# A decoder layer on eight cores: residual by an identity product, layer norms by quarters in PSUM, last chunks in pieces

**Trace summary.** One profiled execution on the slowest core, in us unless ns is written; L12 is line 12 of the kernel. 1 busy time (PEld: TensorE's weight loads), 2 busy tenths in 40 slices (PEclk: granted clock), 3 DMA queues, 4 the chain that ended last, 5 costly groups with the idle time before them and its releaser, 6 DMA issues.

```text
span 341.0 us, 5193 instructions; the slowest of 8 cores (335.9 to 341.0 us)
## 1 busy us (share of the span) xinstructions
PE 313.9 (92%) x1886; PEld 269.7 (79%) x1886; DVE 229.3 (67%) x302; ACT 192.8 (57%) x291; POOL 183.8 (54%) x101
## 2 busy tenths in 40 slices
PE   6999998989996999979999997897999999899991
PEld 6788998878895999869889996675886788688870
DVE  2661577564487623375676456568899999999756
ACT  4565756638624514465454456556777677777650
POOL 3975442723752754785502719752477477477600
PEclk9999999979999999999999999999999999999998
DMA  6996630125560573143302685997799999999901
GB/s 181 329 321 223 185 124 3 60 63 105 171 159 1 146 102 120 68 133 118 123 2 62 188 270 187 312 314 279 269 274 314 318 326 336 338 334 328 299 5 62
DMA packets 18914, 64.37 MB, mean 189 GB/s; under 512 B 2496, under 2 KB 2496, under 8 KB 18888
## 3 DMA queue, kind: packets, MB, share of 16 engines
q1 hardware_dynamic: 18888, 64.03, 60.3%
HBM read 63.46 MB, written 0.56 MB: 188 GB/s over the span
## 4 chain that ended last, share of the span: by engine, by line
PE 37%; DVE 18%; issue 15%; ACT 12%; DMA 11%; POOL 5%; SPq 1%; DVEq 0%; ACTq 0%; POOLq 0%
PE ps L1035 10%; PE ps L1037 10%; PE ps L1036 10%; DVE x_t L866 4%; DMA raw_late<-w_down 3%; DMA raw<-w_gu 3%; DMA raw<-w_down 3%; PE ps L1057 3%; DMA x_raw<-xt 2%; ACT w_hi L689 2%; ACT x_t L689 2%; PE ps L1190 2%; DVE k_parts L881 2%; ACT k_parts L703 2%; DVE pt_parts L984 2%
## 5 line engine op out<-in xcount | busy, mean ns | idle before, releaser
L654 POOL TENSOR_TENSOR w_lo<-raw,w_hi 128x1024 fp32r<-128x1024 f32 (+1 forms) x27 | 67.6, 2513 | 49.0 <-ACT w_hi L689 49.0
L1035 PE MATMUL ps<-w_hi,x_t 128*128 128x256 f32 (+1 forms) x192 | 54.6, 284 | 0.3 <-DVE v_parts L903 0.3
L1037 PE MATMUL ps<-w_hi,x_t 128*128 128x256 f32 (+1 forms) x192 | 54.0, 281 | 0.0
L1036 PE MATMUL ps<-w_lo,x_t 128*128 128x256 f32 (+1 forms) x192 | 53.9, 281 | 0.0
L866 DVE TENSOR_TENSOR x_t<-raw,x_t 128x1024 fp32r<-128x1024 f32 x23 | 42.8, 1870 | 8.2 <-ACT x_t L689 8.1
L689 ACT ACTIVATE w_hi<-raw 128x1024 fp32r<-128x1024 f32 (+1 forms) x36 | 37.6, 1055 | 12.7 <-PE ps L1037 7.0
L1035 PE MATMUL ps<-x_t,w_hi 128*128 128x512 f32 x96 | 39.6, 413 | 0.7 <-DVE x_t L866 0.6
L1037 PE MATMUL ps<-x_t,w_lo 128*128 128x512 f32 x96 | 37.7, 393 | 0.0
L1036 PE MATMUL ps<-x_t,w_hi 128*128 128x512 f32 x96 | 37.7, 393 | 0.0
L1035 PEld LDWEIGHTS ps<-w_hi,x_t 128*128 128x128 f32 x192 | 36.3, 189 | 0.6 <-DVE v_parts L903 0.4
L1036 PEld LDWEIGHTS ps<-w_lo,x_t 128*128 128x128 f32 x192 | 36.2, 189 | 0.1
(11 more groups left out here) (134 smaller groups left out, 764.1 us busy)
## 6 DMA issues: line engine op xcount, KB each, us to landing
raw<-w_gu SPq DMA_DIRECT2D x22, 512.0 KB, 8.5
raw_late<-w_gu SPq DMA_DIRECT2D x22, 512.0 KB, 9.0
raw<-w_feat SPq DMA_DIRECT2D x16, 512.0 KB, 3.9
raw<-w_down SPq DMA_DIRECT2D x14, 512.0 KB, 8.2
raw<-w_out SPq DMA_DIRECT2D x8, 512.0 KB, 4.9
raw_late<-w_down SPq DMA_DIRECT2D x8, 512.0 KB, 8.6
x_raw<-xt SPq DMA_DIRECT2D x5, 512.0 KB, 11.1
raw<-w_v SPq DMA_DIRECT2D x4, 512.0 KB, 3.9
```

Of the source, the lines that this page charges most:

```text
L654: pool.tensor_tensor(lo, raw, hi.bitcast(F32), ALU.subtract).then_inc(lo_pool, 1)
L1035: pe.matmul(dst, w[0], v[0], start=first, stop=False)
L1036: pe.matmul(dst, w[0], v[1], start=False, stop=False)
L1037: return pe.matmul(dst, w[1], v[0], start=False, stop=last)
```

**Old kernel.**

- median of 3 runs: 343.51 us
- the profiled execution, its time and its span: 342.76 us, 341.0 us
- TensorE matmuls busy: 313.9 us (92%)
- VectorE busy: 229.3 us (67%)
- ScalarE busy: 192.8 us (57%)
- GpSimd busy: 183.8 us (54%)
- read from HBM: 63.46 MB, 188 GB/s over the span
- chain that ended last: PE 37%, DVE 18%, issue 15%, ACT 12%, DMA 11%

**Reference program.**

```python
def hybrid_mixer(x, ...):             # 12 attention heads and a short gated convolution, width 1024
    proj = x @ w_in
    ...
    mixed = jnp.concatenate([out_a, out_b, out_c, out_d], axis=-1)
    return mixed @ w_out

def swiglu_ffn(x, w_gate, w_up, w_down):
    return (jax.nn.silu(x @ w_gate) * (x @ w_up)) @ w_down

x = layer_norm(DN_ALPHA * x + hybrid_mixer(x, ...), ln1_g, ln1_b)
x = layer_norm(DN_ALPHA * x + swiglu_ffn(x, w_gate, w_up, w_down), ln2_g, ln2_b)
```

**Patch.**

- The residual row block `x_own` becomes a unit of the weight ring (`xo`). It is scaled by ALPHA while it is split into hi and lo, and two products with an identity matrix open the output projection's sums. VectorE's add of the residual in the first layer norm is gone.
- Sums of both projections now stand in three pieces of 512, 256 and 256 columns, in three PSUM banks. The last two chunks of the output projection and the last four of the down projection run piece by piece.
- Layer norms centre and scale by quarters of 256 columns, from PSUM. Of the first, the first two quarters are transposed ahead of the gate products, the other two between them; a quarter's low part is taken behind the next quarter's scaling. Of the second, ScalarE and GpSimd do the last quarter.
- ScalarE's load of the Silu table moves from ahead of its four `x1` copies to behind them. The down products of chunks 16 to 21 all follow the last gate products.

```diff
-WARM_START, WARM_LN = 44, 56
+WARM_START, WARM_LN, WARM_TURN = 44, 34, 8
...
-    s += [("o", 6), ("o", 7), ("ln1",)]
+    s += [("o_last", piece) for piece in range(PIECES)] + [("ln1",)]
     for g in range(GROUPS):
         s.append(("gu", g, 0))
         if g:
             s += [("ht", g - 1)]
         s += [("gu", g, part) for part in range(1, 4)]
         s += [("silu", g)]
-        if g:
-            s.append(("down", 2 * g - 2))
-            if g == GROUPS - 1:
-                s.append(("ht", g))
-            s.append(("down", 2 * g - 1))
-    s += [("down", 2 * GROUPS - 2), ("down", 2 * GROUPS - 1), ("ln2",)]
+        if 0 < g < GROUPS - 2:
+            s += [("down", 2 * g - 2), ("down", 2 * g - 1)]
+    s += [("down", c) for c in range(2 * GROUPS - 6, 2 * GROUPS - 4)] + [("ht", GROUPS - 1)]
+    s += [("down_last", piece) for piece in range(PIECES)] + [("ln2",)]
     return s
 
 
+PIECES = 3
+COLS = [slice(0, HALF), slice(HALF, HALF + GW), slice(HALF + GW, D)]
...
-    units += [("wo", j) for j in range(KC)]
+    units += [("xo",)] + [("wo", j) for j in range(KC)]
     for g in range(GROUPS):
         units += [("gu", g, part) for part in range(4)]
-        if g:
+        if 0 < g < GROUPS - 2:
             units += [("wd", 2 * g - 2), ("wd", 2 * g - 1)]
-    units += [("wd", 2 * GROUPS - 2), ("wd", 2 * GROUPS - 1)]
+    units += [("wd", c) for c in range(2 * GROUPS - 6, 2 * GROUPS)]
...
+Y_BANKS = [3, 4, 7]
...
+                elif what == "ln2":
+
+                    cols = slice(3 * GW, D)
+                    pool.wait_ge(rows_loaded[1], 32)
+                    pool.wait_ge(last_scaled, 1)
+                    pool.tensor_tensor(y[:, cols], y[:, cols], ln_rows[:, 2, cols], ALU.mult).then_inc(last_step, 1)
+                    pool.wait_ge(last_step, 1)
+                    pool.tensor_tensor(y[:, cols], y[:, cols], ln_rows[:, 3, cols], ALU.add).then_inc(last_done, 1)
...
-                    act.activation(hi, raw, ACT.Copy).then_inc(hi_ready, 1)
+                    act.activation(hi, raw, ACT.Copy, scale=ALPHA if UNITS[n] == ("xo",) else 1.0)\
+                       .then_inc(hi_ready, 1)
...
+                        for part in range(4):
+                            act.wait_ge(x1_turned, part + 1)
+                            act.activation(act_hi[:, 2 * part:2 * part + 2, :],
+                                           ps[:, X1_BANKS[part], 0:GW].rearrange("p (k n) -> p k n", k=2), ACT.Copy)\
+                               .then_inc(x1_hi, 1)
 
                         act.activation(table_t[:, :], eps_t[:, :], ACT.Silu)
-                    for part in range(4) if n == 0 else ():
-                        act.wait_ge(x1_turned, part + 1)
-                        act.activation(act_hi[:, 2 * part:2 * part + 2, :],
-                                       ps[:, X1_BANK + part, 0:GW].rearrange("p (k n) -> p k n", k=2), ACT.Copy)\
-                           .then_inc(x1_hi, 1)
+                    else:
+
+                        act.wait_ge(shift_ready, 1)
+                        act.activation(y[:, 3 * GW:D], bank_piece(Y_BANKS, 2), ACT.Identity, bias=shift[:, 0:1],
+                                       scale=std[:, 1:2]).then_inc(last_scaled, 1)
+                        act.wait_ge(last_done, 1)
+                        act.dma_start(out[:, 3 * GW:D], y[:, 3 * GW:D]).then_inc(stored, 16)
...
-            def layer_norm(n, banks, ready):
-
-                g, b = ln_rows[:, 2 * n, :], ln_rows[:, 2 * n + 1, :]
-                halves = [slice(half * HALF, (half + 1) * HALF) for half in range(2)]
-                if n == 0:
-                    dve.wait_ge(own_loaded, 16)
-                dve.wait_ge(rows_loaded[n], 32)
-                for half, cols in enumerate(halves):
-                    dve.wait_ge(done, ready[half])
-                    dve.scalar_tensor_tensor(out=y[:, cols], in0=y[:, cols], scalar=ALPHA,
-                                             in1=ps[:, banks[half], :], op0=ALU.mult, op1=ALU.add)\
-                       .then_inc(y_added, 1)
-                    dve.wait_ge(y_added, 2 * n + half + 1)
-                    op = dve.bn_stats(stats[:, half, :], y[:, cols])
+            def statistics(n, banks, what):
+
+                for piece, cols in enumerate(COLS):
+                    total = bank_piece(banks, piece)
+                    dve.wait_ge(done, DONE[what, piece])
+                    if n:
+                        dve.scalar_tensor_tensor(out=total, in0=y[:, cols], scalar=ALPHA, in1=total,
+                                                 op0=ALU.mult, op1=ALU.add).then_inc(y_added, 1)
+                        dve.wait_ge(y_added, piece + 1)
+                    op = dve.bn_stats(stats[:, piece, :], total)
                 chain(op)
                 dve.bn_aggr(mv[:, :], stats[:, :, :]).then_inc(ln_stats, 1)
                 dve.wait_ge(ln_stats, n + 1)
-                for half, cols in enumerate(halves):
-                    dve.scalar_tensor_tensor(out=y[:, cols], in0=y[:, cols], scalar=mv[:, 0:1], in1=g[:, cols],
-                                             op0=ALU.subtract, op1=ALU.mult).then_inc(y_centred, 1)
-                    if half == 0:
-                        dve.wait_ge(ln_std, n + 1)
-                        chain(dve.reciprocal(std[:, 1:2], std[:, 0:1]))
-                    dve.wait_ge(y_centred, 2 * n + half + 1)
-
-                    parts = 2 - n
-                    for part in range(parts):
-                        at = slice(cols.start + part * HALF // parts, cols.start + (part + 1) * HALF // parts)
-                        dve.scalar_tensor_tensor(out=y[:, at], in0=y[:, at], scalar=std[:, 1:2], in1=b[:, at],
-                                                 op0=ALU.mult, op1=ALU.add).then_inc(ln_done, 1)
+                dve.wait_ge(rows_loaded[n], 32)
+
+            def inverse(n):
+
+                dve.wait_ge(ln_std, n + 1)
+                dve.reciprocal(std[:, 1:2], std[:, 0:1]).then_inc(std_inverse, 1)
+                dve.wait_ge(std_inverse, n + 1)
+
+            def quarter_bank(banks, quarter):
+
+                piece, at = (0, quarter * GW) if quarter < 2 else (quarter - 1, 0)
+                return ps[:, banks[piece], at:at + GW]
+
+            def centre(n, banks, quarter):
+
+                bank = quarter_bank(banks, quarter)
+                cols = slice(quarter * GW, (quarter + 1) * GW)
+                dve.scalar_tensor_tensor(out=bank, in0=bank, scalar=mv[:, 0:1], in1=ln_rows[:, 2 * n, cols],
+                                         op0=ALU.subtract, op1=ALU.mult).then_inc(y_centred, 1)
+
+            def scale(n, banks, quarter):
+
+                cols = slice(quarter * GW, (quarter + 1) * GW)
+                dve.wait_ge(y_centred, 4 * n + quarter + 1)
+                dve.scalar_tensor_tensor(out=y[:, cols], in0=quarter_bank(banks, quarter), scalar=std[:, 1:2],
+                                         in1=ln_rows[:, 2 * n + 1, cols],
+                                         op0=ALU.mult, op1=ALU.add).then_inc(ln_done, 1)
+
+            def x1_low(part):
+
+                at = (slice(None), slice(2 * part, 2 * part + 2), slice(None))
+                dve.wait_ge(x1_hi, part + 1)
+                dve.tensor_tensor(act_lo[at], ps[:, X1_BANKS[part], 0:GW].rearrange("p (k n) -> p k n", k=2),
+                                  act_hi[at].bitcast(F32), ALU.subtract).then_inc(x1_lo, 1)
...
+                    if UNITS[n] == ("xo",):
+                        op = dve.scalar_tensor_tensor(out=lo, in0=raw, scalar=ALPHA, in1=hi.bitcast(F32),
+                                                      op0=ALU.mult, op1=ALU.subtract)
+                    else:
+                        op = dve.tensor_tensor(lo, raw, hi.bitcast(F32), ALU.subtract)
+                    op.then_inc(lo_dve, 1)
...
+                    statistics(0, O_BANKS, "o_last")
+                    for quarter in range(4):
+                        centre(0, O_BANKS, quarter)
+                        if quarter == 0:
+                            inverse(0)
+                        scale(0, O_BANKS, quarter)
+                        if quarter:
+                            x1_low(quarter - 1)
+                    x1_low(3)
...
+                    statistics(1, Y_BANKS, "down_last")
+                    for quarter in range(3):
+                        centre(1, Y_BANKS, quarter)
+                        if quarter == 0:
+                            inverse(1)
+                            dve.tensor_scalar(shift[:, :], mv[:, 0:1], std[:, 1:2], -1.0, ALU.mult, ALU.mult)\
+                               .then_inc(shift_ready, 1)
+                        scale(1, Y_BANKS, quarter)
...
+            def turn_x1(part):
+
+                pe.wait_ge(ln_done, part + 1)
+                for j in range(2):
+                    k = 2 * part + j
+                    op = pe.transpose(ps[:, X1_BANKS[part], j * P:(j + 1) * P], y[:, k * P:(k + 1) * P], ident[:, :])
```

(94 more changed lines are left out.)

35 lines of the change are left out of this document (16 added, 19 removed).

**Outcome.** The edit cost 1.7% of the run time.

The changed kernel takes 356.09 us (median of 6 runs, 349.19 to 368.13) against 346.67 us for the kernel before on the same chip (343.13 to 354.41). The ratio of the two is 1.0172, with a 95% interval of 1.0119 to 1.0225: the change made the kernel 1.7% slower.

What follows compares the result with a forecast made beforehand. The prediction held the feed-forward part bound by its weight feed. It summed 0.3 (first norm) + 0.7 (tail) + 2.0 (second norm) - 0.8 (residual) = 2.2 us faster: 341.3 us, range 338.3 to 344.0.

Steps and rivals of the forecast that it cites:

- The residual as one more unit of the weight ring: Ahead of and in the output projection: the residual's split and some 0.9 us of identity products, 0.8 us counted as added.
- The first gate product: First layer norm: without the add and with work by quarters, TensorE's first gate product comes 3.3 us earlier.
- a later weight feed: Behind the first norm: ScalarE's first split near 237, feed up to 2 us later, so 0.3 of 3.3 us gained.
- The tail: End of the down projection: four chunks kept back shorten TensorE's rest after the last weight lands; 0.7 us saved.
- The second norm: Second layer norm: 0.7 us from a 256-wide last piece, 1.3 from quarters shared with ScalarE and GpSimd; 2.0 saved together.
- The 256-column pieces: TensorE's products in both projections: 256-column pieces should cost nothing beyond their columns.
- a late feed and delayed heads together: Slower side: feed 2 us late through to the end, heads delayed 2 more, second norm giving only 1.5: 346.0 us.

**Why the prediction was wrong.**

The main cause, outright: the change took work out of the layer norms but put new work and new waits into the in-order queues of VectorE and ScalarE, which already carried the weight feed, and TensorE then stood idle at three places it had not stood at before (2.4, 3.7 and 2.0 us on the slowest core), and behind the first two it mostly ran at half clock for some microseconds. With the residual back on VectorE, the output projection back in two banks, the Silu table and the transposes back ahead of the gate products, and the last down products back in their places, the kernel ran at 0.9995 of the time before (interval 0.9960 to 1.0029); with all of the change it ran at 1.0172. What those five edits undo is therefore the whole of the net loss, to within that interval.

- **The residual as one more unit of the weight ring was priced at 0.8 us, and it cost about 3.** The first norm's statistics started at a median of 228.6 us over the cores instead of 224.7, 3.9 later. I had added up the split and the identity products, and not asked what the unit moves: every split of `w_out` goes one step later, in between the value evacuations and the last head's softmax on VectorE, which started 3.15 us later (median of the cores). With VectorE adding the residual instead, in a kernel whose other edits all lie behind the norm, the softmax was back to within 0.3 us and the statistics started at 225.45 us on eight cores, 3.15 earlier; another kernel with the same program up to there gave 227.1 on six cores, 1.5 earlier, so the size is not sharp.
- **The third sum was not priced at all.** Three pieces need three PSUM banks, and the third was the scores' bank, so TensorE waited 2.4 us for the last head's softmax to be read out. With the projection in two banks and the ring unit kept, that wait vanished and the statistics started at 226.65 us, 2.0 earlier. The two losses overlap, as the one makes the softmax late and the other makes TensorE wait for it: with both undone the statistics started 3.3 to 3.45 us earlier.
- **The first gate product came earlier as forecast.** On the slowest cores, from the last product of the output projection to the first gate product it was 6.96 us before (227.76 to 234.72) and 3.81 after (230.84 to 234.65): 3.15 won against 3.3 predicted, 1.1 of it ahead of the standard deviation and 2.05 behind it. Operations on 256 columns in PSUM took 0.48 us where I had put 0.40 to 0.45.
- **That this gain would be lost to a later weight feed was the right mechanism with the wrong size.** I put ScalarE's first weight split up to 2 us later than before, near 237 us, and counted 0.3 us of the 3.3 as kept. It came at 239.95; relative to the norm's centring it was 2.9 us later than before. TensorE then waited 3.7 us for the first SiLU product on every core, and on seven of the eight the clock fell behind that wait (a granted clock of 0.67 to 0.88 from 245 to 255 us), which I had not counted at all. From the first norm's first statistics to the second norm's last it took 110.65 us instead of 106.4, so nothing was kept and 4.25 us were lost, of which the tail below has 1.2. Loading the Silu table ahead of the copies alone brought this to 108.05. Moving VectorE's SiLU product ahead of a weight split did not (111.05): the wait only moved, from 3.73 us at one place to 1.39 and 2.18 at two.
- **The tail was forecast to save 0.7 us, and it cost about 1.2.** Keeping the last chunks of `w_down` for the end left one gate product, where there had been two down products and one gate product, between the SiLU of group 9 (the last group but one) and its transposes. TensorE waited 1.25 to 1.98 us there in the changed kernel, 1.6 to 3.9 once the other four parts were undone, and not at all before. With the down products put back as well, the time from the first norm's first statistics to the second norm's last fell from 108.05 to 106.85 us and the ratio to the kernel before from 1.0059 to 0.9995.
- **The second norm gave 0.7 to 0.8 us, not 2.0.** Its last add to the end of the span took 6.7 us instead of 7.5 on the slowest cores. I had let time fall with the number of columns; 256 columns take 0.43 to 0.48 us where 512 took 0.67 to 0.75.
- **The 256-column pieces cost TensorE nothing beyond their columns, as forecast:** where the clock is full they start 0.12 us apart, the 512-column ones 0.23.

The forecast time was 341.3 us, 2.2 faster than before; I had named a late feed and delayed heads together as the strongest way to the slower side, at 346.0 us. Both happened, each larger than there, and with them two losses that it lacked: the third bank and the tail. The runs that count took 349.19 to 350.29 us.

What stays open: whether the quarters gain anything by themselves. In the kernel with all five edits above, which keeps the quarters, TensorE's first gate product came 4.96 us behind the standard deviation and ScalarE's first weight split 5.52, on all eight cores, against 4.8 and 5.15 before, so at the first norm they gained nothing; the second norm's 0.7 us is in that kernel, and it was still no faster than the kernel before. The quarters with interleaved transposes and the table loaded early were not tried without the other parts.

**What to carry to other kernels.**

An engine's queue runs in order, so price a new instruction by what stands behind it: here a table load of 1.28 us, moved from an idle gap to a place just ahead of the weight splits, cost 2.6 us, and one extra weight unit made a softmax in the same queue 3.15 us late. Filler work between a producer and its consumer (here two products) is slack that somebody uses; before moving it to the end, look whether the consumer waits. When one engine is freed to start earlier, find what it will ask for next and whether the feed starts earlier too.

**What the runs showed of the hardware that I had not expected.**

A wait of TensorE can cost more than its length, and need not. In the changed kernel all eight cores waited 3.7 us at the same place. On the slowest core the granted clock of the window from 245 to 255 us behind it was 0.67, a mix of the level of 2.4 GHz and that of 1.2 GHz, and 512-column products started about 0.43 us apart instead of 0.23; on core 2 it was 1.00 and the products started 0.23 us apart at once. With the wait at 2.25 us (Silu table loaded ahead of the copies) it was 1.00 on all six cores read, and with waits of 1.39 and 2.18 us at two places 0.83 on four of six. The Trainium skill's page "TensorE: Matmul & The Clock Gate" (Part 1) says that the throttled state is the default and activity releases it; the traces agree in direction on the cores whose clock fell.

VectorE's weight split of 128 x 1024 took 1.21 us while GpSimd was idle and 2.6 to 3.4 where it met a split of GpSimd's. Changed kernel, slowest core:

```profile
242.09 2.45 POOL L668 TENSOR_TENSOR x_t<-raw,x_t 128x1024 fp32r<-128x1024 f32 x1 [8.02 <-ACT x_t L712]
...
245.88 1.21 DVE L918 TENSOR_TENSOR x_t<-raw,x_t 128x1024 fp32r<-128x1024 f32 x1
...
317.07 6.46 DVE L918 TENSOR_TENSOR x_t<-raw_late,x_t 128x1024 fp32r<-128x1024 f32 x2
```

The split that starts at 242.99 takes 2.62 us and ends at 245.61, 1.07 behind the end of GpSimd's (244.54): it looks as if it had waited for it, and had not merely run slower. The two in a row from 317.07 took 6.46 us, with GpSimd busy for all of the window from 315 to 325 us. The Trainium skill's "GPSIMD Engine Reference" (1. Specifications) says that the two engines share SBUF interfaces and that VectorE instructions with two SBUF inputs contend; this trace agrees, at 2.2 to 2.8 times the duration. The centring of the kernel before paid the same, 1.75 us beside a split of GpSimd's and 0.74 without one:

```profile
228.72 2.40 POOL L654 TENSOR_TENSOR w_lo<-raw,w_hi 128x1024 fp32r<-128x1024 f32 x1
...
232.58 0.74 DVE L846 SCALAR_TENSOR_TENSOR y<-y,mv,ln_rows 128x512 f32<-128x512 f32 x1
```

In the changed kernel, with its data in PSUM, it takes 0.49 us for half the columns beside a split of GpSimd's (231.70 to 234.06) and 0.48 without one.
